# Hybrid decoder layer on eight cores: first transfers in halves and in sequence, constants multiplied meanwhile, feed-forward weights fetched by place

## The chip, the cores and the metric

The kernel runs as one program on the 8 cores of one Trainium2 chip. Each core works on one batch row and one of two interleaved halves of its tokens, with no exchange between cores. The metric is the device time of the slowest core in microseconds (us). Three runs of the kernel before gave a median of 1170.57 us (1170.48 to 1174.27).

## The reference, cut to what matters

```python
h = rmsnorm(x, norm_mix_g)                       # 1024 features
q, k, v, u, g = split(h @ w_in)                  # five projections to 512 columns
A = diff_attention(q, k, v, ...)                 # 4 heads, two softmax maps each, causal, ALiBi
u = causal_depthwise_conv(u, conv_w, conv_b)     # width 4
R = rg_lru(u, w_rg, b_rg, w_ig, b_ig, lru_L) * gelu(g)
x = x + concat(A, R) @ w_out
x = x + square(relu(rmsnorm(x, norm_mlp_g) @ w_up)) @ w_down      # 1024 -> 4096 -> 1024
y = rmsnorm(x, final_g)
```

Batch 4, 4096 tokens, model width 1024. The input x and all weights are float32 in HBM.

## The kernel before, in words

A core holds all 4096 positions of its batch row, transposed, in 8 chunks of 512 positions (`xb[c]`, 128 partitions by 8 by 512), and owns every second block of 128 positions (2048 in all). It computes keys, values and the recurrence for all positions, but queries, gate, output and feed-forward for its own.

Phase A, once per chunk c: `X[c % 2]` is fetched by GpSimd's DMA queue, which turns float32 into bf16 on the way. ScalarE squares it in two halves (`sq`, L761), TensorE sums the squares (`st`, L596), VectorE and GpSimd make the inverse roots (`ms` L912, `pw` L1212, `d4` L920), TensorE spreads them over the partitions (`bc`, L626) and ScalarE copies them to `RB` (L767). The projections are groups of 8 matmuls, named k, v, u (8 of 128x512, L603) and q, g (2 times 8 of 128x256, L651), each written as a half a and a half b, so that other work can stand between. Their weights come in float32 by SyncE's queue (`wst`, L1310), into memory that is free in the beginning: WK and later WG in the tile K, WV in V, WQ in RI, WU in LM. They are multiplied by the norm's gain and cast to bf16 into `WIN` in 8 pieces each, shared by VectorE (L905), ScalarE (L752) and GpSimd (L1206).

Beside it runs attention: 544 units of 256 keys and a pair of query blocks. A unit is 4 matmuls S (L706), one exponential on ScalarE (L814, or two of 256 columns, L810) and 4 matmuls O (L727). The recurrence of a chunk passes from VectorE (convolution, scan) to TensorE (gates, L657), ScalarE and GpSimd; once a chunk ScalarE does one square root and one gelu (`sg`, L797 and L799), for which it loads other tables.

Phase B: 18 sets of weights `WS` (2 halves each, GpSimd's queue, L1258) for the output projection and four times up and down, for each of two halves f of the own tokens. `WS[0]` lies where `WIN` of k and v lay, `WS[1]` where `WIN` of q and u lay. The residual x comes by `xr` (L1320), which waits until the recurrence of chunk 7 is finished.

No engine chooses at run time. A planner (`make_plan`) simulates the engines with written costs, priorities and dependences, and what it gives is a fixed order for each engine; each engine then runs its own list in that order, waiting on semaphores. A projection group or a group of phase B (a "filler") takes one of three PSUM banks `F` and gives it back when it has been read out. GpSimd's DMAs are issued in its own list, between its arithmetic, and SyncE's in its list.

At the very start GpSimd issues the transfer of `wgate_b`, writes constants and the zeros of QP (`places`), waits there for the four constants that SyncE fetches (`d_const`), and only then issues x of chunks 0 and 1.

Of the kernel before, what the change touches and what calls it, by code (L numbers as in the profile page):

```python
# [186 lines left out]
def make_plan():  # L187
# [11 lines left out]


    for g in range(5):
        P.add("SP", ("wst", g), 0.1, g, casts(WK) if g == WG else [])
        P.add("DQ", ("wsd", g), 10.0, (1, 2, 3, 5, 6)[g], [("wst", g)])
        for c8 in range(8):
            e = cast_engine(g, c8)
            P.add(e, ("wc", g, c8), {"DVE": 0.45, "ACT": 0.62, "POOL": 0.72}[e], -1, [("wsd", g)])

    for c in range(NC):
        gs = groups_of(c)
        P.add("POOL", ("x", c), 1.2, 0.2, [fin(g) for g in groups_of(c - 2)] if c >= 2 else [])  # L210
        P.add("DQ", ("xd", c), 10.0, 4 * c, [("x", c)])
        for hh in range(2):
            prev = ([("F", ("st", c), "a")] if hh else ([("F", ("st", c - 1), "b")] if c else []))
            P.add("ACT", ("sq", c, hh), 1.8, 1.4, [("xd", c)] + prev)
# [11 lines left out]
        for h in range(4):  # L226
            group(("k", c, h), 1.78, base, [("xd", c)] + casts(WK) + (bc if c or h > 1 else []))
            P.add("DVE", ("kev", c, h), 0.69, 0, [fin(("k", c, h)), ("rb", c)] + (casts(WK, WG) if c >= 4 else []),
                  give=("k", c, h))
        for s in range(4):  # L230
            group(("v", c, s), 1.78, base + 1, [("xd", c)] + casts(WV) + bc)
            P.add("ACT" if v_on_act(c) else "DVE", ("vev", c, s), 0.69, 0,
                  [fin(("v", c, s)), ("pw", c)] + (casts(WV) if c >= 4 else []), give=("v", c, s))
        for i in range(2):
            group(("q", c, i), 1.9, base + 2, [("xd", c)] + casts(WQ) + bc)
            P.add("DVE", ("qev", c, i), 0.69, 0, [fin(("q", c, i)), ("rb", c)], give=("q", c, i))
        for cg in range(4):
            m = 4 * c + cg
            two = [(mm // 4, mm % 4) for mm in ([m - 2] if m >= 2 else [])]
            group(("u", c, cg), 1.78, base + 3, [("xd", c)] + casts(WU) + bc + [("conv",) + t for t in two])  # L240
# [16 lines left out]
        for i in range(2):  # L257
            group(("g", c, i), 1.9, base + 4, [("xd", c)] + casts(WG) + bc + ([("mx", c - 1)] if c else []))
            P.add("DVE", ("gev", c, i), 0.69, 0, [fin(("g", c, i)), ("rb", c)] + ([("mx", c - 1)] if c else []),
                  give=("g", c, i))  # L260
# [4 lines left out]
    P.add("POOL", ("places", 0), 3.0, -0.5)  # L265
# [30 lines left out]
    for S in range(18):  # L296
        for part in range(2):
            P.add("POOL", ("ws", S, part), 1.2, 0.2,
                  [fin(g) for g in (set_groups(S - 2) if S >= 2 else groups_of(7))])
            P.add("DQ", ("wsd2", S, part), 10.0, 40 + S, [("ws", S, part)])  # L300
# [4 lines left out]
    for f in range(2):  # L305
        for tt in range(2):
            P.add("SP", ("xr", f, tt), 0.1, 0, lru_done if f == 0 else [("S", NU - 1), ("PV", NU - 1)])
            P.add("DQ", ("xrd", f, tt), 10.0, 39, [("xr", f, tt)])
# [74 lines left out]
def build_program(debug=False):  # L383
# [24 lines left out]
    with ExitStack() as es:  # L408
# [91 lines left out]
        def act_place(f, j, tt):  # L500
# [5 lines left out]
        d_x = [sem(f"d_x{i}") for i in range(2)]  # L506
        d_wst = [sem(f"d_wst{g}") for g in range(5)]
# [15 lines left out]
        s_wcp, s_pw, s_ucb, s_W, s_bx, s_mx, s_pt, s_hm, s_mpw, s_cpool = (sem(n) for n in (  # L523
            "s_wcp", "s_pw", "s_ucb", "s_W", "s_bx", "s_mx", "s_pt", "s_hm", "s_mpw", "s_cpool"))
# [8 lines left out]
        def casts_done(w, g):  # L533

            ks = [("wc", g, c8) for c8 in range(8)]
            w.wait_ge(s_wcd, upto([k for k in ks if cast_engine(g, k[2]) == "DVE"]))
            w.wait_ge(s_wca, upto([k for k in ks if cast_engine(g, k[2]) == "ACT"]))
            w.wait_ge(s_wcp, upto([k for k in ks if cast_engine(g, k[2]) == "POOL"]))

# [14 lines left out]
        def pe_program(e):  # L554
# [51 lines left out]
            def filler(g, half):  # L606
# [4 lines left out]
                if kind == "st":  # L611
                    c = g[1]
                    w.wait_ge(s_cpool, 1)
# [18 lines left out]
                elif kind in GROUPS:  # L632
                    c, x = g[1], g[2]
                    w.wait_ge(d_x[c % 2], 16 * (c // 2 + 1))
                    XC = X[c % 2]
                    if kind == "k":
                        casts_done(w, WK)
                        ins = eight(B[:], half, lambda j: WIN[WK][:, j, x * 128:(x + 1) * 128], lambda j: XC[:, j, :])
                    elif kind == "v":
                        casts_done(w, WV)  # L640
                        ins = eight(B[:], half, lambda j: XC[:, j, x * 128:(x + 1) * 128], lambda j: WIN[WV][:, j, :])
                    elif kind == "u":
                        casts_done(w, WU)
# [86 lines left out]

            for key in order["PE"]:
# [8 lines left out]
        def act_program(e):  # L740
# [9 lines left out]
            def weight(g, c8):  # L750
                w.wait_ge(d_wst[g], 16)
# [3 lines left out]
            def squares(c, hh):  # L755
                w.wait_ge(d_x[c % 2], 16 * (c // 2 + 1))
# [121 lines left out]
        def dve_program(e):  # L878
# [24 lines left out]
            def weight(g, c8):  # L903
                w.wait_ge(d_wst[g], 16)
# [270 lines left out]
        def pool_program(e):  # L1175
            w = Lane(e)
            e.dma_start(out=wgate_b[:], in_=wgate[:, :, :]).then_inc(d_gate, 16)
            e.memset(ones_bf[:], 1.0)
            e.memset(ones_f[:], 1.0)
            e.memset(onec[:], 1.0)  # L1180
            e.memset(qc[:], 0.25)
            e.memset(mhalf[:], -0.5).then_inc(s_cpool, 1)

            def chunk(c):
# [3 lines left out]
                e.dma_start(out=X[c % 2][:], in_=xb[c]).then_inc(d_x[c % 2], 16)  # L1188

            def places():  # L1190

                for i in range(NQP):
                    ins = e.memset(QP[i][:], 0.0)
# [9 lines left out]
            def weight(g, c8):  # L1203
                w.wait_ge(d_const, 64)
                w.wait_ge(d_wst[g], 16)
# [50 lines left out]
            def slices(Sx, part):  # L1256
                w.wait_ge(s_f, f_upto(set_groups(Sx - 2) if Sx >= 2 else groups_of(7)))
# [40 lines left out]
        def sp_program(e):  # L1298
# [148 lines left out]
```

## Time and profile before

| | |
|---|---|
| median of three runs | 1170.57 us |
| the profiled execution, its own time | 1171.39 us |
| its span on the slowest core (core 5) | 1169.4 us |
| spans of the eight cores | 1162.6 to 1169.4 us |
| TensorE (PE) busy | 1058.7 us, 91% |
| VectorE (DVE), ScalarE (ACT), GpSimd (POOL) busy | 52%, 53%, 20% |
| PE's longest wait | 29.3 us, for X of chunk 0 |

Busy times are of the core with the longest span. A matmul's end is modelled, so "busy" is not "at its peak"; start-to-start distances tell more. The own time of the profiled execution is 2.0 us above its span. The granted clock is a share of TensorE's full 2.4 GHz: 1.00 and 0.50 are its two levels.

### The profile page before, as it was taken

The numbers are of one execution on the slowest core, as the hardware profiler recorded it, in microseconds if no ns is written. First come the engines' busy times: TensorE is split into PE (matmuls) and PEld (weight loads), VectorE is DVE, ScalarE is ACT, GpSimd is POOL, SyncE is SP. The second block draws the span as 40 slices with busy tenths as digits, with TensorE's granted clock in tenths as the row PEclk, the third lists the DMA queues.
The fourth block names the chain that finished last, engine by engine and source line by source line (L and its number), as shares of the span: only waits on it lengthen the run. The fifth ranks groups of instructions, "written<-read, shape, count | busy, mean of one in ns | idle before, by whom it ended". The sixth has DMA issues, their size and how long they took to land.

```text
span 1169.2 us, 24280 instructions; the slowest of 8 cores (1162.6 to 1169.4 us)
## 1 busy us (share of the span) xinstructions
PE 1058.7 (91%) x8515; PEld 636.7 (54%) x8640; DVE 613.2 (52%) x1231; ACT 619.7 (53%) x924; POOL 234.4 (20%) x254
## 2 busy tenths in 40 slices
PE   0779798889999999999699999999999899999994
PEld 0355556666768768777577544444444344444441
DVE  1278869787756754657522434343447243433435
ACT  1355958879898998988989321211222221211221
POOL 2122525434123240232421200000003200000000
PEclk9799899989999999999899999999999899999997
DMA  9702020202020020000850755444446634444403
GB/s 235 215 1 38 2 37 1 38 2 38 2 38 3 2 38 2 2 2 2 133 157 2 190 84 84 76 73 73 73 73 141 148 57 83 77 73 73 72 2 143
DMA packets 9621, 75.51 MB, mean 65 GB/s; under 512 B 1184, under 2 KB 1568, under 8 KB 1696
## 3 DMA queue, kind: packets, MB, share of 16 engines
q0 software_dynamic: 6480, 46.40, 24.6%
q1 hardware_dynamic: 3024, 27.56, 6.7%
q8 instruction: 72, 1.18, 0.4%
q14 instruction: 45, 0.37, 0.1%
HBM read 111.97 MB, written 8.39 MB: 103 GB/s over the span
## 4 chain that ended last, share of the span: by engine, by line
PE 79%; issue 7%; DVE 6%; ACT 5%; DMA 2%; POOL 1%; DVEq 0%; ACTq 0%; SPq 0%; another core or an unknown queue 0%; POOLq 0%
PE F L603 51%; PE O L727 11%; PE S L706 9%; PE F L651 4%; DMA X<-xb 2%; PE F L596 1%; ACT PT L814 1%; PE F L630 1%; DVE UC L984 1%; DVE RI L1007 1%; PE F L657 1%; DVE OC L1036 1%; ACT L799 1%; PE F L626 0%; ACT SQ L761 0%
## 5 line engine op out<-in xcount | busy, mean ns | idle before, releaser
L814 ACT ACTIVATE PT<-S,BT 128x512 bf16<-128x512 f32 x512 | 321.4, 699 | 40.6 <-PE S L706 36.9
L727 PE MATMUL O<-V,PT 128*128 128x129 bf16 x2176 | 213.4, 222 | 27.2 <-ACT PT L814 14.2
L706 PE MATMUL S<-QP,K 128*128 128x128 bf16 x2176 | 212.0, 221 | 4.5 <-DVE QP L1022 1.9
L727 PEld LDWEIGHTS O<-V,PT 128*128 128x128 bf16 x2176 | 149.5, 98 | 73.8 <-issue 48.3
L850 ACT ACTIVATE AM<-R 128x512 bf16<-128x512 f32 x64 | 40.1, 629 | 238.1 <-DVE R L1088 204.5
L1088 DVE SCALAR_TENSOR_TENSOR R<-F,RBM 128x512 f32<-128x512 f32 x128 | 88.4, 691 | 136.2 <-PE F L603 135.9
L603 PE MATMUL F<-X,WIN 128*128 128x512 bf16 x476 | 125.8, 394 | 35.4 <-DMA X<-xb 27.8
L706 PEld LDWEIGHTS S<-QP,K 128*128 128x128 bf16 x2176 | 147.2, 99 | 18.9 <-issue 9.0
L603 PE MATMUL F<-AM,WS 128*128 128x512 bf16 x622 | 150.7, 379 | 1.9 <-DVE X L1096 0.3
L603 PE MATMUL F<-LM,WS 128*128 128x512 bf16 x620 | 151.3, 379 | 1.1
L603 PE MATMUL F<-V,WS 128*128 128x512 bf16 x503 | 111.8, 382 | 0.6 <-issue 0.2
L603 PE MATMUL F<-HM,WS 128*128 128x512 bf16 x500 | 110.9, 379 | 0.6
L603 PEld LDWEIGHTS F<-AM,WS 128*128 128x128 bf16 x640 | 61.2, 98 | 74.3 <-issue 5.7
L603 PEld LDWEIGHTS F<-LM,WS 128*128 128x128 bf16 x640 | 61.9, 98 | 72.7 <-issue 1.1
L1258 POOL DMA_DIRECT2D WS<-wml x36 | 19.8, 552 | 360.5 <-PE F L603 333.1
L603 PEld LDWEIGHTS F<-X,WIN 128*128 128x128 bf16 x512 | 47.7, 101 | 78.7 <-issue 42.4
L603 PEld LDWEIGHTS F<-V,WS 128*128 128x128 bf16 x512 | 50.5, 99 | 62.6 <-issue 3.1
L603 PEld LDWEIGHTS F<-HM,WS 128*128 128x128 bf16 x512 | 50.0, 98 | 60.5 <-issue 0.6
L984 DVE SCALAR_TENSOR_TENSOR UC<-UB,pv,UC 128x512 f32<-128x512 f32 x96 | 73.2, 763 | 8.4 <-issue 0.8
L850 ACT ACTIVATE LM<-R 128x512 bf16<-128x512 f32 x64 | 40.3, 630 | 70.1 <-DVE R L1088 70.1
L1096 DVE TENSOR_TENSOR K<-F,K 128x512 f32<-128x512 f32 x64 | 44.2, 691 | 61.8 <-PE F L603 57.9
L1096 DVE TENSOR_TENSOR X<-F,X 128x512 f32<-128x512 f32 x64 | 44.1, 691 | 61.6 <-PE F L603 58.5
(113 smaller groups left out, 1169.4 us busy)
## 6 DMA issues: line engine op xcount, KB each, us to landing
WS<-wml POOLq DMA_DIRECT2D x36, 1024.0 KB, 13.9
X<-xb POOLq DMA_DIRECT2D x8, 1024.0 KB, 8.8
K<-win SPq DMA_DIRECT2D x2, 2048.0 KB, 23.1
X<-xo SPq DMA_DIRECT2D x2, 2048.0 KB, 12.4
K<-xo SPq DMA_DIRECT2D x2, 2048.0 KB, 12.2
yT<-X SPq DMA_DIRECT2D x4, 1024.0 KB, 9.0
yT<-K SPq DMA_DIRECT2D x4, 1024.0 KB, 4.0
V<-win SPq DMA_DIRECT2D x1, 2048.0 KB, 24.2
```

What stands on the lines that cost most here:

```text
L596: ins = e.matmul(B[:, s:s + 1], lhsT=src[:, c0 + c, s * 128:(s + 1) * 128], rhs=ones_bf[:, 0:1], start=(half == "a" and s == 0 and c == 0) ...
L603: ins = e.matmul(B, lhsT=lhs(c), rhs=rhs(c), start=(c == 0), stop=(c == 7))
L630: ins = e.matmul(B[:], lhsT=ones_f[:], rhs=D4M[:].rearrange("p s t -> p (s t)"), start=True, stop=True)
L651: ins = e.matmul(B[:, y * 256:(y + 1) * 256], lhsT=WIN[wi][:, j, b0:b0 + 128], rhs=own(XC[:, j, :]), start=(j == 0), stop=(j == 7))
L706: ins = e.matmul(B[:, c0:c0 + 128], lhsT=kT, rhs=Qp[:, q0:q0 + 128], start=(x == 0 and m == 0), stop=(x == 1 and m == 1 and not is_diag(n)))
L727: ins = e.matmul(O[:, m, o0:o0 + 129], lhsT=Pt[:, p0:p0 + 128], rhs=V[:, kb, h, :], start=(u == 0 and x == 0), stop=(x == 1 and is_diag(n)))
L814: ins = e.activation(out=Pt[:], in_=B[:], func=AF.Exp, bias=BT[:, col:col + 1], scale=0.125)
L850: e.activation(out=act_place(f, n, tt), in_=R[q % NR][:], func=AF.Square).then_inc(s_upa, 1)
L984: ins = e.scalar_tensor_tensor(out=o[:], in0=u[:, 1 + k:513 + k], scalar=pcol(PC_CW + cg * 4 + k), in1=o[:], op0=ALU.mult, op1=ALU.add)
L1088: e.scalar_tensor_tensor(out=R[q % NR][:], in0=F[bank["up", f, k, tt, n]][:], scalar=0.0, in1=RBM[tt][:], op0=ALU.max, op1=ALU.mult).then_ ...
L1096: e.tensor_tensor(out=X1[f][:, tt, n, :], in0=F[bank["dn", f, k, tt, n]][:], in1=X1[f][:, tt, n, :], op=ALU.add).then_inc(s_dne, 1)
L1258: e.dma_start(out=WS[Sx % 2][:, 4 * part:4 * part + 4, :], in_=wml[Sx % 9][:, 4 * part:4 * part + 4, :]).then_inc(d_ws[Sx % 2], 16)
```

## The change

It has four parts.

1. The fetches of x and of the five `WIN` weights are cut into halves of 4 of the 8 blocks, each with a semaphore of its own. GpSimd issues x of chunk 0 first of all. The first weights (`wst` of WK) wait on SyncE until the first half of x has landed; x of chunk 1 waits until the first half of WK has landed; WV, WQ, WU and WG wait until the first half of x of chunk 1 has landed (WG also, as before, until WK is cast). Casts, squares and group halves a wait for their half alone (q and g for both).
2. GpSimd writes `ones_bf` first. The other constants and the transfer of `wgate_b` go into `places`, which now stands behind x of chunk 0.
3. TensorE multiplies `ones_bf` by itself, 240 matmuls of 128x128 into `S[2]`, before its list begins. Nothing reads the result.
4. The fetch of WS set 0 waits for the k and v groups of chunk 7, and of set 1 for its q and u groups, where both waited for all groups of chunk 7.

The costs, priorities and dependences of the planner are changed accordingly, and with them the order on all engines.

```diff
+NWARM = 240
...
+def set_before(S):
+    if S >= 2:
+        return set_groups(S - 2)
+    return [g for g in groups_of(7) if g[0] in ("kv", "qu")[S]]
...
     for g in range(5):
-        P.add("SP", ("wst", g), 0.1, g, casts(WK) if g == WG else [])
-        P.add("DQ", ("wsd", g), 10.0, (1, 2, 3, 5, 6)[g], [("wst", g)])
+        for q in range(2):
+            P.add("SP", ("wst", g, q), 0.1, g, (casts(WK) if g == WG else [("xd", 0, 0)] if g == WK else
+                  [("xd", 1, 0)]) + ([("wst", g - 1, 1)] if g and not q else [("wst", g, 0)] if q else []))
+            P.add("DQ", ("wsd", g, q), 3.6, (1, 3, 4, 5, 6)[g], [("wst", g, q)])
...
             for s in range(4):
-            group(("v", c, s), 1.78, base + 1, [("xd", c)] + casts(WV) + bc)
+            group(("v", c, s), 1.78, base + 1, sources(c, WV, 0) + bc, sources(c, WV, 1))
...
-    P.add("POOL", ("places", 0), 3.0, -0.5)
+    P.add("POOL", ("places", 0), 2.5, -1.5, [("x", 0, 1)])
...
# TensorE
+                    if kind in "qg":
+                        chunk_half(w, c, 0)
+                        chunk_half(w, c, 1)
+                        casts_done(w, wi)
+                    elif half == "a":
+                        chunk_half(w, c, 0)
+                        casts_done(w, wi, range(4))
+                    else:
+                        chunk_half(w, c, 1)
+                        casts_done(w, wi)
...
+            w.wait_ge(s_ones, 1)
+            for i in range(NWARM):
+                e.matmul(S[NS - 1][:, 0:128], lhsT=ones_bf[:], rhs=ones_bf[:], start=True, stop=True)
...
# ScalarE
             def squares(c, hh):
-                w.wait_ge(d_x[c % 2], 16 * (c // 2 + 1))
+                chunk_half(w, c, hh)
                 if hh:
                     w.wait_ge(s_sta, apos["st", c])
...
# GpSimd
-            e.dma_start(out=wgate_b[:], in_=wgate[:, :, :]).then_inc(d_gate, 16)
-            e.memset(ones_bf[:], 1.0)
+            e.memset(ones_bf[:], 1.0).then_inc(s_ones, 1)
...
-            def chunk(c):
+            def chunk(c, q):
                 if c >= 2:
                     w.wait_ge(s_f, f_upto(groups_of(c - 2)))
                     w.wait_ge(s_sq, count["sq", c - 2, 1])
-                e.dma_start(out=X[c % 2][:], in_=xb[c]).then_inc(d_x[c % 2], 16)
+                elif c:
+                    w.wait_ge(d_wst[WK][0], 16)
+                e.dma_start(out=X[c % 2][:, 4 * q:4 * q + 4, :],
+                            in_=xb[c][:, 4 * q:4 * q + 4, :]).then_inc(d_x[c % 2][q], 16)
...
             def slices(Sx, part):
-                w.wait_ge(s_f, f_upto(set_groups(Sx - 2) if Sx >= 2 else groups_of(7)))
+                w.wait_ge(s_f, f_upto(set_before(Sx)))
...
# SyncE
-                    g = a[0]
-                    if g == WG:
+                    g, q = a
+                    if g == WK:
+                        chunk_half(w, 0, 0)
+                    elif g == WG:
                         casts_done(w, WK)
-                    e.dma_start(out=stages[g], in_=win[g]).then_inc(d_wst[g], 16)
+                    else:
+                        chunk_half(w, 1, 0)
+                    e.dma_start(out=stages[g][:, 4 * q:4 * q + 4, :],
+                                in_=win[g][:, 4 * q:4 * q + 4, :]).then_inc(d_wst[g][q], 16)
```

How TensorE's list begins before (L603 with X,WIN is k or u, with WIN,X is v; L596 the sums of squares; L626 bc; L651 q; L706 the first attention scores):

```order
L603 MATMUL F<-X,WIN 128x512 x12
L596 MATMUL F<-ones_bf,SQ 128x1 x16
L603 MATMUL F<-X,WIN 128x512 x4
L596 MATMUL F<-ones_bf,SQ 128x1 x16
L626 MATMUL F<-D,ones_f 128x512
L603 MATMUL F<-X,WIN 128x512 x16
L603 MATMUL F<-WIN,X 128x512 x32
L651 MATMUL F<-X,WIN 128x256 x32
L706 MATMUL S<-QP,K 128x128 x12
```

And in the changed kernel (L617 sums of squares, L647 bc, L624 k, v and u, L677 q, L732 scores), where before the first score stand also three k groups of chunk 1 and two u halves of chunk 0:

```order
L760 MATMUL S<-ones_bf 128x128 x240
L617 MATMUL F<-ones_bf,SQ 128x1 x32
L624 MATMUL F<-X,WIN 128x512 x4
L647 MATMUL F<-D,ones_f 128x512
L624 MATMUL F<-X,WIN 128x512 x28
L617 MATMUL F<-ones_bf,SQ 128x1 x32
L624 MATMUL F<-WIN,X 128x512 x4
L647 MATMUL F<-D,ones_f 128x512
L624 MATMUL F<-WIN,X 128x512 x24
L624 MATMUL F<-X,WIN 128x512 x4
L624 MATMUL F<-WIN,X 128x512 x4
L624 MATMUL F<-X,WIN 128x512 x20
```

Behind these twelve rows come q (L677, 32 matmuls), 8 matmuls of u and then the first score. The sums of squares moved ahead of the first k group, and 32 matmuls of 128x512 (24 of k, 8 of u) moved ahead of attention.

GpSimd's list of the changed kernel behind the writing of `ones_bf`, with what each row waits for (RS<-SM is `pw`; `d_wst0a` is the first half of WK, `s_ms` the means of the squares):

```order
L1215 DMA X<-xb 128x2048 x2
L1220 MEMSET ones_f 128x128
L1221 MEMSET onec 128x1
L1222 MEMSET qc 128x1
L1223 MEMSET mhalf 128x4
L1224 DMA wgate_b<-wgate 128x1024
L1226 MEMSET QP 128x512 x3
L1229 MEMSET V 128x60 [waits d_const]
L1230 COPY V<-v1sb 128x4
L1245 TENSOR_TENSOR RS<-SM,mhalf 128x4 [waits s_ms,s_cpool]
L1239 TENSOR_SCALAR WIN<-K,pv 128x512 [waits d_wst0a]
L1215 DMA X<-xb 128x2048 x2
```

The second DMA row, x of chunk 1, moved behind `pw` of chunk 0 and one cast.

Further on, TensorE's list of before where the first group of phase B stands (WS0 is set 0; numbers are buffers):

```order
L706 MATMUL S1<-QP2,K 128x128 x4
L706 MATMUL S2<-QP2,K 128x128 x4
L727 MATMUL O<-V,PT5 128x129 x4
L727 MATMUL O<-V,PT0 128x129 x4
L706 MATMUL S0<-QP2,K 128x128 x4
L706 MATMUL S1<-QP2,K 128x128 x4
L706 MATMUL S2<-QP2,K 128x128 x4
L706 MATMUL S0<-QP2,K 128x128 x4
L706 MATMUL S1<-QP2,K 128x128 x4
L603 MATMUL F0<-AM,WS0 128x512 x4
```

And of the changed kernel:

```order
L683 MATMUL F1<-UCB1,wgate_b 128x512
L753 MATMUL O<-V,PT2 128x129 x4
L732 MATMUL S2<-QP0,K 128x128 x4
L753 MATMUL O<-V,PT3 128x129 x4
L732 MATMUL S0<-QP0,K 128x128 x4
L683 MATMUL F2<-UCB1,wgate_b 128x512
L624 MATMUL F0<-AM,WS0 128x512 x4
L753 MATMUL O<-V,PT4 128x129 x4
L732 MATMUL S1<-QP0,K 128x128 x4
L624 MATMUL F0<-LM,WS0 128x512 x4
```

The first group of phase B stands behind 451 finished units before and behind 412 now, right behind the last gates of chunk 7. The last root and gelu stand behind 444 exponentials before and 417 now. Until the last unit of attention, 84 matmuls that read WS stand in the list before, and 124 now.

## Rows read from the trace of the kernel before

**Rows 1.** Stretches of the run: us, busy of each engine, clock, DMA share, GB/s.

```profile
0.00:60.00 60.00, 23.64 (x118) 10.47 (x119) 9.56 (x22) 14.55 (x20) 10.32 (x25) 0.91 0.80 219
60.00:120.00 60.00, 52.33 (x412) 32.04 (x410) 47.84 (x127) 34.05 (x50) 14.84 (x19) 0.94 0.10 19
...
120.00:180.00 60.00, 52.12 (x427) 33.16 (x426) 45.14 (x105) 45.67 (x61) 25.11 (x21) 0.89 0.11 19
180.00:240.00 60.00, 50.93 (x541) 36.71 (x539) 50.38 (x108) 47.40 (x71) 26.62 (x22) 0.97 0.11 19
...
560.00:600.00 40.00, 30.31 (x383) 25.15 (x381) 13.97 (x22) 36.26 (x54) 13.21 (x11) 0.87 0.95 194
```

**Rows 2.** The chain that ended last, first 140 us: start, us, what.

```profile
2.43 7.92 DMA v1sb<-v
...
10.98 17.91 DMA X<-xb
...
29.35 5.01 PE F L603 x12
...
62.25 0.40 PE S L706 x4
...
64.21 0.47 PE S L706 x8
...
69.02 0.85 PE S L706 x8
...
78.55 7.77 PE F L603 x36
```

**Rows 3.** Instructions in order of time, the start: start, us, engine, line.

```profile
2.28 0.22 POOL L1178 MEMSET ones_bf<- 128x128 bf16 x1
...
18.01 1.80 POOL L1206 TENSOR_SCALAR WIN<-K,pv 128x512 bf16<-128x512 f32 x2 [5.96 <-DMA K<-win]
...
34.84 1.91 ACT L761 ACTIVATE SQ<-X 128x2048 bf16<-128x2048 bf16 x1 [3.96 <-PE F L596]
...
37.91 1.04 POOL L1212 TENSOR_TENSOR RS<-SM,mhalf 128x4 f32<-128x4 f32 x1 [18.11 <-DVE SM L912]
```

**Rows 4.** Stretches of the start, columns as in rows 1.

```profile
29.35:34.40 5.05, 5.05 (x20) 1.87 (x21) 0.00 (x0) 1.53 (x1) 0.00 (x0) 1.00 1.00 256
...
40.30:43.20 2.90, 2.04 (x2) 0.52 (x3) 0.02 (x1) 0.72 (x2) 0.45 (x1) 0.50 1.04 345
43.20:47.70 4.50, 4.48 (x11) 1.64 (x12) 2.45 (x5) 1.70 (x3) 1.50 (x3) 0.51 0.97 324
47.70:52.00 4.30, 4.30 (x21) 1.96 (x20) 2.57 (x5) 0.27 (x1) 0.00 (x0) 1.00 0.70 248
...
62.20:70.00 7.80, 5.40 (x75) 4.55 (x76) 4.55 (x19) 6.73 (x10) 0.71 (x1) 0.88 0.01 2
70.00:78.50 8.50, 6.45 (x65) 4.89 (x64) 5.93 (x23) 6.68 (x12) 3.14 (x4) 0.71 0.01 2
```

**Rows 5.** Transfers of the first 110 us: queues, then issues, KB each, us to landing.

```profile
q1 hardware_dynamic: 1296, 10.78, 29.7%
q0 software_dynamic: 516, 3.05, 18.0%
...
K<-win SPq DMA_DIRECT2D x2, 2048.0 KB, 23.8
...
V<-win SPq DMA_DIRECT2D x1, 2048.0 KB, 26.9
RI<-win SPq DMA_DIRECT2D x1, 2048.0 KB, 36.9
```

**Rows 6.** Transfers on the page: the same of the whole run.

```profile
X<-xb POOLq DMA_DIRECT2D x8, 1024.0 KB, 8.8
```

**Rows 7.** Instructions in order of time, around the last root and gelu.

```profile
566.81 1.28 ACT L797 ACT_TABLE_LOAD   x1
...
574.60 0.59 PE L727 MATMUL O<-V,PT 128*128 128x129 bf16 x4 [7.06 <-ACT PT L814]
```

More of the change, by code:

```diff
@@ L226, in make_plan @@
         for h in range(4):
-            group(("k", c, h), 1.78, base, [("xd", c)] + casts(WK) + (bc if c or h > 1 else []))
+            group(("k", c, h), 1.78, base, sources(c, WK, 0) + (bc if c or h > 1 else []), sources(c, WK, 1))
             P.add("DVE", ("kev", c, h), 0.69, 0, [fin(("k", c, h)), ("rb", c)] + (casts(WK, WG) if c >= 4 else []),
@@ L234, in make_plan @@
         for i in range(2):
-            group(("q", c, i), 1.9, base + 2, [("xd", c)] + casts(WQ) + bc)
+            group(("q", c, i), 1.9, base + 2, both(c, WQ) + bc)
             P.add("DVE", ("qev", c, i), 0.69, 0, [fin(("q", c, i)), ("rb", c)], give=("q", c, i))
@@ L239, in make_plan @@
             two = [(mm // 4, mm % 4) for mm in ([m - 2] if m >= 2 else [])]
-            group(("u", c, cg), 1.78, base + 3, [("xd", c)] + casts(WU) + bc + [("conv",) + t for t in two])
+            group(("u", c, cg), 1.78, base + 3, sources(c, WU, 0) + bc + [("conv",) + t for t in two], sources(c, WU, 1))
             P.add("DVE", ("uev", c, cg), 0.85, 0, [fin(("u", c, cg)), ("rb", c)] + [("conv",) + t for t in two],
@@ L257, in make_plan @@
         for i in range(2):
-            group(("g", c, i), 1.9, base + 4, [("xd", c)] + casts(WG) + bc + ([("mx", c - 1)] if c else []))
+            group(("g", c, i), 1.9, base + 4, both(c, WG) + bc + ([("mx", c - 1)] if c else []))
             P.add("DVE", ("gev", c, i), 0.69, 0, [fin(("g", c, i)), ("rb", c)] + ([("mx", c - 1)] if c else []),
@@ L298, in make_plan @@
             P.add("POOL", ("ws", S, part), 1.2, 0.2,
-                  [fin(g) for g in (set_groups(S - 2) if S >= 2 else groups_of(7))])
-            P.add("DQ", ("wsd2", S, part), 10.0, 40 + S, [("ws", S, part)])
+                  [fin(g) for g in set_before(S)])
+            P.add("DQ", ("wsd2", S, part), 7.5, 40 + S, [("ws", S, part)])
     def slices(S):
@@ L307, in make_plan @@
             P.add("SP", ("xr", f, tt), 0.1, 0, lru_done if f == 0 else [("S", NU - 1), ("PV", NU - 1)])
-            P.add("DQ", ("xrd", f, tt), 10.0, 39, [("xr", f, tt)])
+            P.add("DQ", ("xrd", f, tt), 7.5, 40.5 + 9 * f, [("xr", f, tt)])
             ps = [4 * f + 2 * tt, 4 * f + 2 * tt + 1]
@@ L505, in build_program @@
         d_const, d_y, d_gate = sem("d_const"), sem("d_y"), sem("d_gate")
-        d_x = [sem(f"d_x{i}") for i in range(2)]
-        d_wst = [sem(f"d_wst{g}") for g in range(5)]
+        d_x = [[sem(f"d_x{i}{q}") for q in "ab"] for i in range(2)]
+        d_wst = [[sem(f"d_wst{g}{q}") for q in "ab"] for g in range(5)]
         d_ws = [sem(f"d_ws{i}") for i in range(2)]
@@ L531, in f_upto, with casts_done @@
             return max(fpos[g] for g in groups)
-        def casts_done(w, g):
-            ks = [("wc", g, c8) for c8 in range(8)]
+        def casts_done(w, g, pieces=range(8)):
+            ks = [("wc", g, c8) for c8 in pieces]
             w.wait_ge(s_wcd, upto([k for k in ks if cast_engine(g, k[2]) == "DVE"]))
```

43 lines of the change are left out of this document (23 added, 20 removed).

## The prediction

> **What bounds the kernel now.** I read the stretches of the whole run first. From 0 to 60 us TensorE is busy for 23.6 us only, in the next three stretches for 52.3, 52.1 and 50.9 of 60, so 36.4 us and 24.6 us are idle there; the stretch from 560 to 600 has 9.7 us idle and a clock of 0.87 [rows 1]. TensorE's 1058.7 us busy of the page are most of the span, and the kernel's end is TensorE's: what counts is how much of its waiting and of its time at the low clock goes.
>
> Then the chain at the start, where the reader is to see three links: constants until 10.35, because GpSimd waits for them before it issues x; x from 10.98 to 28.89, 17.91 us; matmuls from 29.35, the first attention score at 62.25 [rows 2]. The third view, small stretches, shows the clock. From 29.35 to 34.40 the record says 1.00, but 12 matmuls of 128x512 take 5.01 us, 0.42 each, against 7.77 for 36, 0.216 each, at 78.55: they ran at 1.2 GHz, whatever the record says before its first change [rows 2, 4]. From 40.3 to 47.7 it says 0.50, after a gap with little in it; after 4.5 us of matmuls it is 1.00 [rows 4].
>
> Last the transfers. In the first 110 us the weights' queue took 29.7% of the 16 engines for 10.78 MB, so 2.1 MB (one set) take 6.4 us of all engines; the x queue took 18.0% for three x and `wgate_b` (3.25 times 1 MB written), so 6.1 us for an x [rows 5]. An x by itself takes 8.8 us to land [rows 6], so 2.7 us of it are none of its bytes.
>
> **The change, part by part.** All is reckoned against the profiled execution's own 1171.4 us, 0.8 above the median shown.
>
> The warm-up. `ones_bf` was written by 2.5 us behind a DMA issue that now comes later [rows 3]; I take 2. Eight S matmuls of 128x128 take 0.85 us at the low level and 0.47 at the high one, 0.106 and 0.059 each [rows 2]. With 4.5 us at the low level as from 43.2 [rows 4], 42 matmuls, and 198 times 0.059 behind, it is 16.2 us: it ends at 18.1. Bounds: 16 if it is all at the high level (14.2 us), 27.5 if all low (25.4 us). It computes nothing, and the sums of squares queue behind it.
>
> What queues there matters: ScalarE's second square waits for the first sum (1.91 us), as it did for PE at 34.84; then the second sum, `ms`, the root on GpSimd (1.04 us), one cast (0.9 us, half of 1.80) [rows 3], and only then does GpSimd issue x of chunk 1. From 18.1: sum 0.4, square 1.9 and handover, sum 0.5, `ms` 0.2, root 1.1, cast 0.9, issue 0.6: 23.8. x of chunk 0 (issued at 2, first half after 3.05 + 2.7 = 5.8 us at 8) and WK (first half about 14, second 17) are there before, and the k groups run from 23 to 31, beside the wait for what follows. The first half of x of chunk 1 lands at 23.8 + 5.8 = 29.6; then SyncE issues WV: 2.7 + 3.2 + 1 for the rest of x, first half at 36.5, and then a half each 3.2 us: WV 39.7, WQ 46.1, WU 49.3 and 52.5, WG 55.7 and 58.9.
>
> A rule speaks against this sequence. The Trainium skill ("DMA: Bandwidth & Descriptors", "Anatomy of one DMA") gives each DMA about 2.0 us that don't scale with size. By that the three links in series add some 6 us in which nothing flows, as an estimate from that page; by my rows it is 2.7 for each of three, and the sum above holds them. The trace agrees in kind: 8.8 against 6.1.
>
> From 37.4 (cast) TensorE has v (32 matmuls), three k groups of chunk 1 (24) and two u halves (8): 64 times 0.216 = 13.8 us, `bc` 0.9, q 32 halves of that width 3.5, and 2.2 us more because it begins at the low level after a gap. First score at 57.8 instead of 62.25: **-4.4 us**. Ahead of the old order by then: 32 matmuls, 6.9, two sums 0.8, `bc` of chunk 1 0.9: **-8.6 us**.
>
> From 62.2 to 78.5 TensorE was idle for 16.3 - 11.85 = 4.4 us, and clocks of 0.88 and 0.71 mean 1.9 + 4.9 us at the low level [rows 4], worth 3.4. Now u, k and g halves stand between these units. I take half of 7.8: **-4 us** (0 to -7.8).
>
> Fetch by place. The idle 9.7 us of the stretch from 560 hold one wait of 7.06 us for ScalarE's table loads, root and gelu [rows 1, 7], and 26% of 40 us at the low level, worth up to 5 more: 0 to -14.7. WS0 was issued behind the last g group; now it comes in time for three groups of phase B beside the root and gelu, 24 matmuls, 5.2 us. I take that, the row nearest to it: **-5.2 us**. More than three can't stand there: three banks are held until the residual x lands, and that still waits for the recurrence.
>
> Given back. From 60 to 240 VectorE is busy for 143.4 of 180 us and ScalarE for 127.1 [rows 1], and both have less lead than TensorE. **+2 us** (0 to +9, below).
>
> Costs at nothing: seven times one more x issue, 0.6 us each, on a GpSimd busy at 20%; the halves of weights on SyncE, idle there; constants moved behind x, done by 10 as before, needed at 21. Were GpSimd not free, 4 us at most.
>
> Sum: -4.4 - 8.6 - 4 - 5.2 + 2 = -20.2: own time 1151.2, against the median 1150.4. From ScalarE's side: the first exponential 4.4 earlier, three casts, two squares and a copy more done before it (1.9 + 3.8 + 0.6), so attention ends about 11 earlier; behind it stand 40 matmuls less, 8.6: -19.3. The two agree. I say **1150**.
>
> **Rivals.**
> - *All gaps close.* Warm-up all high (-2), both gaps filled in full (-3.8, -7 more than taken), nothing given back (-2): 1136. For it: the new order has work in each gap. Against: a fixed order seldom closes a gap wholly.
> - *The lead is given back.* VectorE's lead is 4.4 us and 3.4 for casts and key rows, 7.8 in all, against TensorE's 13. If VectorE, at 80% from 60 to 240, sets the pace, -5.2 and the -4 go: 1159. Against: the recurrence of chunk 0 also begins some 20 us sooner.
> - *The warm-up stays low.* It ends at 27.5, and every link behind it is 9.4 us later: 1159.5. For it: that level holds after each gap in rows 4. Against: it rose after 4.5 us of steady matmuls. The Trainium skill ("TensorE: Matmul & The Clock Gate", "Loop structure matters more than you think") calls long waits for DMAs between matmuls what makes TensorE cold; by that the warm-up's clock is lost again in the wait for WV, and the trace agrees with its 0.50 after the gap before 40.3. My sum has the low start in it either way.
> - *Fetch by place does nothing*, since the groups wait for something else: without the 5.2, 1155.
> - *Slower: the weights for g come late.* ScalarE's list has the first cast of WG ahead of the second exponential row, so attention waits for its landing. It lands at 55.7 by my chain; each us later costs one. For it: issued together, V took 26.9, WQ 36.9 and an x 17.91 us [rows 2, 5]. If x of chunk 1 takes those 17.9 and WV's first half 26.9/2, it lands at 75, which only uses up the gain; it decides from 78, and with halves at 4.8 us instead of 3.2 it comes at 84: 1177. Against: with fewer bytes in flight nothing supports these times.
>
> **How the numbers follow.** Forecast, 1142 to 1158: 0.55. All gaps close 0.14, given back 0.14, warm-up low 0.07, place without effect 0.05, slower 0.05. A tenth of the chance lies on each side of 1138 and 1162. A difference below 0.5%, 5.9 us, can't be told from none here, so faster means below 1164.7: all but the last rival and the outer parts of two, 0.90; same 0.06; slower 0.04.
>
> **What would show it.** Warm-up's last matmul at 18 (27 if low). The second square after it, x of chunk 1 issued near 24, DMA engines idle between about 18 and 25. WV's first half at 36 to 37; first score near 58. TensorE's idle time from 60 to 80 halved. Three groups reading WS near the last root and gelu, and a wait there of 2 instead of 7 us. WG landed by 59 and ScalarE not waiting for it. The prediction is wrong if the first score comes after 64, if the stretch from 60 to 240 has more idle time than 24.6 us, or if the stretch after the last k groups of chunk 7 still shows the 7 us.

## The result, and the profile after

The changed kernel takes 1158.12 us (median of four runs, 1157.24 to 1160.42) against 1170.81 beside it: ratio 0.9888, 95% interval 0.9864 to 0.9912. That is 12.7 us faster, inside the stated range of 1138 to 1162; forecast were 20.4 us. It lies just above the forecast's inner interval of 1142 to 1158, and the rival "the lead is given back" (1159) is nearer to it than the forecast itself (1150). The profiled execution has an own time of 1157.24 and a span of 1156.2 us (core 2; the cores lie between 1144.7 and 1156.2). In the series of the experiments some executions had cores with a lower granted clock; all medians below are of runs in which all eight cores kept theirs.

The chain that ended last, first 62 us of the changed kernel: start, us, what. It answers to [rows 2].

```profile
2.44 12.27 DMA v1sb<-v
...
14.84 1.28 ACT L774
...
16.82 1.81 ACT SQ L791
...
19.40 1.92 ACT SQ L791
...
22.50 0.97 POOL RS L1245
...
24.29 7.20 DMA X<-xb
31.55 7.27 DMA V<-win
...
44.17 10.09 PE F L624 x44
...
61.33 0.40 PE S L732 x4
```

The reader sees the links that the prediction named, x of chunk 1 issued at 24.3 and WV at 31.55, and one that it did not: the small constants, fetched beside x of chunk 0, landed at 14.7 instead of 10.35 and held ScalarE's first square, which stands behind three small operations on them. The first score came at 61.33, 0.9 us earlier than before. Two of the experiments have the same start, and there it came at 61.64 and 62.75, so this 0.9 is known to about a microsecond.

Stretches of the changed kernel: us, busy of PE, PEld, DVE, ACT and POOL, clock, DMA share, GB/s. The first is that of the 240 matmuls, the second lies in the wait behind them, the next two lie around the start of the v groups, and the last four answer to [rows 1].

```profile
1.40:16.30 14.90, 14.83 (x240) 14.66 (x240) 0.73 (x4) 1.45 (x2) 3.88 (x12) 1.00 0.91 152
20.00:25.00 5.00, 0.72 (x17) 0.80 (x19) 2.19 (x5) 1.92 (x2) 2.49 (x4) 0.62 0.08 33
34.50:41.00 6.50, 1.12 (x34) 1.08 (x34) 2.77 (x5) 2.63 (x2) 1.79 (x2) 0.79 0.97 318
41.00:45.00 4.00, 4.00 (x8) 1.52 (x8) 0.49 (x1) 0.73 (x2) 0.98 (x1) 0.50 1.03 348
...
0.00:60.00 60.00, 45.35 (x429) 30.37 (x433) 14.80 (x32) 20.79 (x26) 14.65 (x31) 0.89 0.81 220
60.00:120.00 60.00, 55.30 (x517) 36.72 (x524) 52.41 (x161) 45.07 (x69) 15.90 (x20) 1.00 0.11 20
120.00:180.00 60.00, 47.78 (x431) 31.72 (x435) 48.99 (x101) 43.15 (x62) 26.09 (x23) 0.90 0.10 19
180.00:240.00 60.00, 52.18 (x451) 33.45 (x457) 42.80 (x83) 40.47 (x59) 23.28 (x21) 0.93 0.10 19
```

The warm-up took 14.8 us, 0.062 each in the mean. The record says 1.00 all through it, but, as with the first matmuls of the kernel before, it is not to be trusted ahead of its first change: in the first three microseconds the trace counts 10, 13 and 14 matmuls, in the next four 21 or 22 each. So the low level held for about 3 us on this core (about 5 on the core shown of the kernel with 440 matmuls, below) and the high one for the rest. The clock fell again in the wait behind the warm-up (0.62 from 20 to 25 us), before the first k group, and was 0.50 once more from 41 to 45, when the v groups begin after a wait. From 60 to 120 us idle time fell from 7.7 to 4.7 us and the clock rose from 0.94 to 1.00; from 120 to 240 idle time rose from 17.0 to 20.0, and from 240 to 480 from 5.2 to 10.3 (9.0 in the kernel without the 240 matmuls).

The last root and gelu of the changed kernel, TensorE's wait and the rows ahead of it (compare [rows 7], 7.06):

```profile
547.82 1.03 PE L624 MATMUL F<-AM,WS 128*128 128x512 bf16 x4
548.68 1.03 PE L624 MATMUL F<-LM,WS 128*128 128x512 bf16 x4
553.72 0.59 PE L753 MATMUL O<-V,PT 128*128 128x129 bf16 x4 [4.01 <-ACT PT L844]
```

SyncE's transfer of the residual for the second half f waits for the last unit of attention and so marks its end. Before:

```profile
649.22 0.80 SPq L1320 DMA_DIRECT2D K<-xo  x2
```

And in the changed kernel:

```profile
650.08 0.80 SPq L1358 DMA_DIRECT2D K<-xo  x2
```

Attention ends no earlier than before. The gain lies behind it, in two pieces. From this mark to the first transfer of the output it is 235.6 us before and 226.0 in the changed kernel, on each of the eight cores; 8.6 of the 9.6 are the 40 matmuls of phase B that now run inside attention. From there to the first output of the second half f it is 264.0 to 265.6 us before and 259.7 to 262.5 in the changed kernel (265.6 and 261.4 on the two cores shown). Neither the change nor the prediction speaks of this second stretch. What differs in it is one place in TensorE's order. Before, TensorE spreads the inverse roots of the residual's norm (`D4M`) ahead of the first matmuls of the up projection, and waits for them:

```profile
919.25 0.54 PE L596 MATMUL F<-ones_bf,SQX 128*128 128x1 bf16 x16 [2.95 <-ACT SQX L829]
922.24 2.05 PE L630 MATMUL F<-D4M,ones_f 128*128 128x512 f32 x2 [2.46 <-DVE D4M L1112]
```

In the changed kernel 16 matmuls of the up projection stand in that wait (the trace has 15 of them):

```profile
910.47 0.54 PE L617 MATMUL F<-ones_bf,SQX 128*128 128x1 bf16 x16 [2.95 <-ACT SQX L859]
911.09 5.08 PE L624 MATMUL F<-V,WS 128*128 128x512 bf16 x15
916.01 1.02 PE L651 MATMUL F<-D4M,ones_f 128*128 128x512 f32 x2
```

The clock was 0.74 and 0.77 from 918 to 925 and 932 before, and 0.75 and 0.95 from 909 to 915 and 920 in the changed kernel. So 4.2 of the 13.0 us by which the last output begins earlier came from a swap that the planner made as a by-product. It parts the kernels cleanly: the stretch is 264.0 to 265.6 us on every core of the three kernels that have the old start, and 259.7 to 262.7 on every core of the eleven that have the new one. No run moves this place by itself.

### The profile page after: what moved, and what is told of

Its sections match the earlier page's. It is cut to its first block, busy times and chain, and to the rows that moved or that the text cites. A ratio compares the mean times of both kernels' runs of the same rounds, so it can differ in the third digit from the quotient of the medians.

```text
span 1156.2 us, 24824 instructions; the slowest of 8 cores (1144.7 to 1156.2 us)
## 1 busy us (share of the span) xinstructions
PE 1073.2 (93%) x8756; PEld 650.2 (56%) x8880; DVE 608.0 (53%) x1231; ACT 620.2 (54%) x924; POOL 238.9 (21%) x262
## 4 chain that ended last, share of the span: by engine, by line
PE 76%; issue 6%; ACT 6%; DVE 5%; DMA 5%; POOL 1%; DVEq 0%; ACTq 0%; SPq 0%; POOLq 0%
PE F L624 50%; PE O L753 10%; PE S L732 9%; PE F L677 4%; DMA X<-xb 2%; ACT PT L844 1%; DMA v1sb<-v 1%; PE F L617 1%; DMA X<-xo 1%; ACT SQ L791 1%; DVE UC L1014 1%; ACT L829 1%; PE F L651 1%; DMA V<-win 1%; PE F L647 1%
## 5 line engine op out<-in xcount | busy, mean ns | idle before, releaser
L753 PE MATMUL O<-V,PT 128*128 128x129 bf16 x2176 | 211.3, 221 | 19.2 <-ACT PT L844 11.9
L732 PE MATMUL S<-QP,K 128*128 128x128 bf16 x2176 | 211.0, 221 | 3.5 <-ACT PT L844 1.3
L732 PEld LDWEIGHTS S<-QP,K 128*128 128x128 bf16 x2176 | 146.7, 99 | 18.9 <-issue 8.9
L624 PE MATMUL F<-LM,WS 128*128 128x512 bf16 x621 | 153.2, 380 | 1.1
L624 PE MATMUL F<-AM,WS 128*128 128x512 bf16 x619 | 151.9, 380 | 1.8 <-issue 0.4
L624 PE MATMUL F<-X,WIN 128*128 128x512 bf16 x478 | 121.4, 384 | 10.7 <-DVE K L959 3.5
L624 PE MATMUL F<-HM,WS 128*128 128x512 bf16 x501 | 112.4, 379 | 0.7
L624 PE MATMUL F<-V,WS 128*128 128x512 bf16 x503 | 112.4, 383 | 0.5
L624 PEld LDWEIGHTS F<-LM,WS 128*128 128x128 bf16 x640 | 62.0, 98 | 72.4 <-issue 1.7
L624 PEld LDWEIGHTS F<-AM,WS 128*128 128x128 bf16 x640 | 61.3, 98 | 73.2 <-issue 4.9
L624 PEld LDWEIGHTS F<-V,WS 128*128 128x128 bf16 x512 | 50.3, 98 | 61.9 <-issue 2.9
L624 PEld LDWEIGHTS F<-HM,WS 128*128 128x128 bf16 x512 | 49.9, 98 | 60.7 <-issue 1.7
L624 PEld LDWEIGHTS F<-X,WIN 128*128 128x128 bf16 x512 | 47.2, 99 | 54.3 <-issue 14.1
## 6 DMA issues: line engine op xcount, KB each, us to landing
X<-xo SPq DMA_DIRECT2D x2, 2048.0 KB, 12.7
```

What stands on the lines that cost most here:

```text
L624: ins = e.matmul(B, lhsT=lhs(c), rhs=rhs(c), start=(c == 0), stop=(c == 7))
L732: ins = e.matmul(B[:, c0:c0 + 128], lhsT=kT, rhs=Qp[:, q0:q0 + 128], start=(x == 0 and m == 0), stop=(x == 1 and m == 1 and not is_diag(n)))
L753: ins = e.matmul(O[:, m, o0:o0 + 129], lhsT=Pt[:, p0:p0 + 128], rhs=V[:, kb, h, :], start=(u == 0 and x == 0), stop=(x == 1 and is_diag(n)))
```

## The experiments

All are against the changed kernel (1158.1) unless said otherwise.

**Without the 240 matmuls.**

```diff
-            w.wait_ge(s_ones, 1)
-            for i in range(NWARM):
-                e.matmul(S[NS - 1][:, 0:128], lhsT=ones_bf[:], rhs=ones_bf[:], start=True, stop=True)
```

> The changed kernel without the 240 matmuls at the start, order of everything else the same. In the profile of the changed kernel they end at 16.2 us and the first square, which waits for the constants landed at 14.8, ends only at 18.6: so the warm-up delays nothing. Theory A (it gives nothing either, since the low level comes back in the gaps): within 1 us of 1158.1, the k groups of chunk 0 as slow as now. Rival B (it keeps the clock up for the first k groups, or slows x by its own instruction fetches): 2 to 4 us slower if it kept the clock, 1 to 3 faster if it was in x's way, seen as x landing earlier than 11.5.

Measured: 1157.5 (1156.4 to 1158.4). First score at 60.80; TensorE's busy time from 60 to 120 us is 55.9 us against 55.3. The warm-up is worth nothing that these runs can tell. Theory A holds within a microsecond. Rival B's other sign is there, but no larger than executions differ: the first half of x had landed at 10.4 us, against 11.6 in the changed kernel, and 10.9 and 10.7 in the next two experiments, which have the warm-up.

**Without the fetch by place.**

```diff
 def set_before(S):
     if S >= 2:
         return set_groups(S - 2)
-    return [g for g in groups_of(7) if g[0] in ("kv", "qu")[S]]
+    return groups_of(7)
```

> The changed kernel, but both first sets of phase B wait for all groups of chunk 7 again, in the program and in the planner. Theory A (the start itself brought almost nothing by unit 444 of attention, the gain of 12.7 us is the 40 matmuls of phase B more inside attention and what follows): 6 to 10 us slower than the changed kernel, 1164 to 1168. Rival B (the gain is the start's): within 2 us of 1158.

Measured: 1160.9 (1159.4 to 1162.4), so the place gives 2.7 us, and the start with its order 10 to 11. The changed kernel's executions (1157.2 to 1160.4) overlap with these, so the total alone is weak evidence. The traces are firmer: from the end of attention to the first output it is 228.8 us here on each of the eight cores, and 226.0 with the place. Neither expectation: mine of 6 to 10 was wrong, and so was "within 2". TensorE's wait at the last root and gelu is 6.8 us again, after three short ones of 1.6 together, which the changed kernel lacks:

```profile
543.13 0.39 PE L753 MATMUL O<-V,PT 128*128 128x129 bf16 x4 [0.41 <-ACT PT L844]
544.29 0.39 PE L753 MATMUL O<-V,PT 128*128 128x129 bf16 x4 [0.54 <-ACT PT L844]
545.57 0.39 PE L753 MATMUL O<-V,PT 128*128 128x129 bf16 x4 [0.66 <-ACT PT L844]
554.39 0.59 PE L753 MATMUL O<-V,PT 128*128 128x129 bf16 x4 [6.84 <-ACT PT L844]
```

**The planner's costs of the late x halves.**

```diff
-            P.add("DQ", ("xd", c, hh), 3.6 if c or hh else 6.0, ...)
+            P.add("DQ", ("xd", c, hh), (3.6 if hh else 7.0) if c >= 2 else 3.6 if c or hh else 6.0, ...)
-            P.add("DQ", ("xrd", f, tt), 7.5, ...)
+            P.add("DQ", ("xrd", f, tt), 10.0, ...)
```

> The changed kernel with three numbers of the planner as measured: the first half of x from chunk 2 on 7.0 instead of 3.6, the residual x 10.0 instead of 7.5. Only the orders change. Theory A (TensorE's lead is given back from 120 us on because squares and sums are placed for a landing in 3.6 us, and a half takes 6.6 us: 156.8, 200.3 and 392.7 are on the chain that ended last): 3 to 8 us faster than the changed kernel, no x transfer after 60 us on the chain. Rival B (VectorE and ScalarE set the pace from 60 to 240 whatever the order): within 2 us of 1158, the idle time of TensorE from 120 to 240 stays near 20 us.

Measured: 1154.3 (three executions, 1153.0 to 1156.0), 3.8 us faster, and the transfers of x after 60 us are gone from the chain. In the changed kernel they stand on it:

```profile
156.80 6.56 DMA X<-xb
200.27 6.58 DMA X<-xb
392.65 6.15 DMA X<-xb
566.00 9.87 DMA X<-xo
```

That looked like theory A. The experiment with one other cost (below) took it back.

**The fetch by place alone, on the kernel before.**

```diff
+def set_before(S):
+    if S >= 2:
+        return set_groups(S - 2)
+    return [g for g in groups_of(7) if g[0] in ("kv", "qu")[S]]
...
-                  [fin(g) for g in (set_groups(S - 2) if S >= 2 else groups_of(7))])
+                  [fin(g) for g in set_before(S)])
...
-                w.wait_ge(s_f, f_upto(set_groups(Sx - 2) if Sx >= 2 else groups_of(7)))
+                w.wait_ge(s_f, f_upto(set_before(Sx)))
```

> The kernel before with the fetch by place alone, start as before. Theory A (place is most of the gain): 5 to 9 us faster than before, 1162 to 1166. Rival B (place needs the lead of the start to have anything to fill with): within 2 us of 1170.8.

Measured: 1167.3 against 1171.4 beside it, 4.1 us, between the two expectations. It does not need the lead of the start.

**Squares ahead of the constants' operations** (and no warm-up).

```diff
         def act_program(e):
             w = Lane(e)
-            w.wait_ge(d_const, 64)
-            w.wait_ge(s_cpool, 1)
-            e.activation(out=c1[:], in_=pcol(PC_L, 4), func=AF.Exp, scale=-1.0).then_inc(s_cact, 1)
-            ...
-            for key in order["ACT"]:
+            for n, key in enumerate(order["ACT"]):
+                if n == 1:
+                    constants()      # the lines taken out above
```

> The changed kernel without the 240 matmuls, and with ScalarE's three small operations on constants moved behind its first square, so that the square starts when the first half of x lands (near 11) and not when the constants have landed (14.8). Order of the rest as in the changed kernel. Theory (my first score came 3.5 us late because the constants, fetched beside x, landed at 14.8 and held the first square): first square at 11, second near 14, x of chunk 1 issued near 19 instead of 24.3, first score at 57 to 58 instead of 61.3; the time 2 to 4 us below the changed kernel. Rival (the chain goes through other things, such as the casts of the first weights or the landing of the last ones, or the lead is given back later): first score after 60, or first score early and the time within 1.5 us of the kernel without the warm-up, 1157.5.

Measured: 1153.8, 3.7 us below the kernel without the warm-up. Its chain:

```profile
2.45 11.75 DMA v1sb<-v
...
15.29 1.92 ACT SQ L781
...
18.39 0.42 POOL RS L1246
19.45 1.35 POOL WIN L1240
20.80 7.18 DMA X<-xb
28.04 7.77 DMA V<-win
...
57.27 1.73 PE F L624 x8
59.00 0.25 PE S L732 x4
```

The first square stood at 11.7 now, but the second still at 15.3, behind the constants, which land at 14.2. x of chunk 1 is issued at 20.8 and not at 19, the first score comes at 58.85, 2.0 us earlier than without this edit (60.80), and the time falls by 3.7. The first score came a microsecond later than the theory said, and the time fell a little more, 4.3 us below the changed kernel where it had 2 to 4. The order is the same, so 1.7 of the 3.7 us lie behind the first score; where, is not shown.

**Both together.** The edit above and the planner's costs of the third experiment.

> The same, and with it the planner's costs of the late x halves (7.0) and of the residual (10.0). The costs alone gave 1154.3. If the two gains are of different places and add: 1150 to 1152. If the start's lead is lost in the waits between 120 and 480 us anyway: 1153 to 1155.

Measured: 1152.0 (1151.2 to 1152.6), by its number at the edge of the first expectation. Together they are 1.8 us better than the early square alone, where the costs alone had given 3.8: less than additive, and not nothing.

**One cost nudged, as a measure of chance.**

```diff
-            P.add("DVE", ("kev", c, h), 0.69, ...)
+            P.add("DVE", ("kev", c, h), 0.70, ...)
```

> The changed kernel with one cost of the planner, the reading out of a key group, at 0.70 instead of 0.69 us: as right or wrong as before, but the order on all engines falls out otherwise. It tells how much of a difference of 4 us between two orders is chance. Theory (the late x halves explain the 3.8 us): within 1.5 us of 1158.1. Rival (orders scatter by some us whatever the costs): 3 us or more away on either side.

Measured: 1153.8 (1152.8 to 1154.2), 4.3 us faster, with x transfers still on the chain at 153.78 and 389.71. The rival holds: one other order is as far away as the planner's true costs were. It is a near neighbour, not another order on all engines. Run on both costs, the planner gives lists that differ in 10 of TensorE's 2064 places, 2 of ScalarE's and 4 of VectorE's, and in none of GpSimd's and SyncE's; the costs of the third experiment changed 1214 of TensorE's. Where the 4.3 us come from can be seen. Until 122 us the two profiles agree to 0.2 us. The changed kernel behind that, TensorE:

```profile
125.15 0.39 PE L753 MATMUL O<-V,PT 128*128 128x129 bf16 x4 [0.27 <-ACT PT L844]
128.99 1.48 PE L624 MATMUL F<-X,WIN 128*128 128x512 bf16 x3 [3.45 <-DVE K L959]
130.27 1.91 PE L624 MATMUL F<-WIN,X 128*128 128x512 bf16 x4
131.98 1.91 PE L624 MATMUL F<-X,WIN 128*128 128x512 bf16 x4
```

The nudged one:

```profile
124.89 1.03 PE L624 MATMUL F<-WIN,X 128*128 128x512 bf16 x4
125.75 0.39 PE L753 MATMUL O<-V,PT 128*128 128x129 bf16 x4
125.98 1.03 PE L624 MATMUL F<-WIN,X 128*128 128x512 bf16 x4
128.79 1.02 PE L624 MATMUL F<-X,WIN 128*128 128x512 bf16 x4 [1.78 <-DVE K L959]
129.65 1.03 PE L624 MATMUL F<-WIN,X 128*128 128x512 bf16 x4
```

Two halves of v stand in the gap, so that it is 1.78 us and not 3.45, and four matmuls behind it take 1.03 us and not 1.91: the clock did not fall. With the same 24 projection matmuls done since the gap's start, TensorE reaches the next gate matmul (L683) at 132.24 instead of 136.34, 4.1 us earlier. What TensorE waits for in the gap is VectorE, which reads out a key group (L959) and is busy 3.78 of the 4 us in both kernels. Stretches of 4 us in the changed kernel:

```profile
124.00:128.00 4.00, 1.27 (x15) 0.81 (x13) 3.78 (x6) 1.00 (x2) 1.47 (x2) 0.87 0.00 0
128.00:132.00 4.00, 3.01 (x8) 1.19 (x10) 3.79 (x9) 0.00 (x0) 0.61 (x1) 0.50 0.00 0
132.00:136.00 4.00, 4.00 (x16) 1.69 (x15) 2.05 (x9) 0.69 (x1) 0.41 (x1) 0.77 0.00 0
```

and in the nudged one:

```profile
124.00:128.00 4.00, 3.01 (x26) 1.59 (x23) 3.78 (x6) 1.87 (x3) 1.65 (x2) 1.00 0.00 0
128.00:132.00 4.00, 3.21 (x15) 1.50 (x16) 3.79 (x11) 0.00 (x0) 0.61 (x1) 1.00 0.00 0
132.00:136.00 4.00, 4.00 (x20) 1.63 (x18) 3.30 (x10) 2.74 (x5) 2.54 (x2) 1.00 0.01 4
```

**440 matmuls instead of 240.**

```diff
-NWARM = 240
+NWARM = 440
```

> The changed kernel with 440 matmuls at the start instead of 240, so that they end near 27 instead of 16.2 and the first sum of squares comes some 8 us later. Theory A (what the start loses or gains arrives at the end whole, since TensorE is the bound): 6 to 9 us slower, 1164 to 1167, first score near 69. Rival B (the lead of the start is given back between 120 and 560 us, where ScalarE and the order set the pace): 0 to 3 us slower.

Measured: 1170.0 (1168.1 to 1172.0), 11.9 us slower, more than my 6 to 9. The matmuls end at 28.8, x of chunk 1 is issued at 34.2 instead of 24.3, and the first score comes at 70.61, 9.3 us later. Rival B falls: a shift of the start, in an unchanged order, arrives at the end whole, here even with 2.6 us on top.

**The cost at 0.68.**

> The changed kernel with the planner's cost of reading out a key group at 0.68 instead of 0.69. At 0.70 it took 1153.8, 4.3 us less than the changed kernel, with 37 lines of difference in TensorE's order. If orders scatter by chance: anywhere from 1153 to 1162. If the changed kernel's order was an unlucky one: again 1153 to 1155.

Measured: 1157.4 (1156.1 to 1157.6). This says nothing on how orders scatter, for it is no other order. Run on 0.68, the planner gives the same list for every engine as on 0.69, and the same PSUM banks, so this is the changed kernel once more. Its trace has the same gap, TensorE waiting for the same readout with the v halves behind it:

```profile
129.62 1.86 PE L624 MATMUL F<-X,WIN 128*128 128x512 bf16 x4 [3.06 <-DVE K L959]
```

What it gives is a second series of one program: 1158.1 and 1157.4, and 1157.5 for its eight executions together. Against that the nudge at 0.70 is worth 3.7 us and the place 3.3. Whether the changed kernel's order is an unlucky one stays open: two orders near each other were measured, 1157.5 and 1153.8.

**The cost at 0.70 in the kernel before.**

> The kernel before with the same cost at 0.70. It tells whether the 12.7 us between the two kernels carry as much chance on the other side. If the kernel before scatters alike: 2 us or more away from 1171.5, either way. If its order is robust: within 1 us.

Measured: 1172.5 against 1171.2 beside it; ratio 1.001 (0.9999 to 1.0021). That is 1.3 us, between the two expectations, and an interval that holds 1. It says little on chance in the kernel before, for the nudge changes next to nothing there: one half group of v moves behind two entries of attention, 3 of TensorE's 2064 places and 2 of VectorE's.

**Early square and nudge.**

> The changed kernel without the 240 matmuls, the three constants' operations behind the first square, and the cost at 0.70. Early squares gave 3.6 us against the kernel without the matmuls, the cost 4.3 us; they act at different places (the start, and the work of chunk 1 near 130 us). If both add: 1149 to 1151. If the second only removes a wait that the first removes too: 1153.

Measured: 1151.1, ratio to the kernel before 0.9828 (0.9805 to 0.9850). The best of all that ran, 20 us below the kernel before and 7.0 below the changed one. The two add for the greater part: 3.7 and 4.3 apart, 6.4 together against 1157.5, at the upper edge of my 1149 to 1151. The same nudge is worth 2.7 us here on top of the early square (1153.8 to 1151.1), where it gave 4.3 on the changed kernel.

**Without the place, at cost 0.70.**

> The changed kernel at cost 0.70, with both first sets of phase B waiting for all groups of chunk 7. With the changed kernel's own cost this took 2.7 us more (1160.9 against 1158.1); I had taken 5.2. If the fetch by place is worth what its gap shows, 2 to 4 us more than 1153.8: 1156 to 1158. If the 2.7 was chance of the order: within 1 us of 1153.8 or over 1160.

Measured: 1159.4 (1158.9 to 1159.8), so here the place is worth 5.6 us (1153.8 with it), more than my 2 to 4. With the changed kernel's own cost it was 2.7, on the kernel before 4.1. Its size hangs on the order around it; its sign did not in three. The stretch from the end of attention to the first output is again 228.8 us without the place and 226.0 with it, so 2.8 us are common to both pairs; the rest of the 5.6 lies inside attention. Read the other way, the nudge without the place is worth 1.5 us (1160.9 to 1159.4).

## Why the prediction came out as it did

The direction and the range held. Of the mechanism, the start that passes to the end and the earlier work of phase B are what the runs showed; the gap at the last root and gelu was shortened, not filled. The size was off by 7.7 us (6.9 from the sum for the profiled execution, 20.2 against 13.3), and it would have been further off without a gain that the prediction does not have. That part is luck.

- *First score, -4.4: this term was mis-sized; it was -0.9.* The warm-up ended at 16.2, not 18.1, since it began at 1.4 and held the low level for about 3 us, not 4.5; x of chunk 1 was issued at 24.3, forecast 23.8. But a half of x then took 7.2 us to land, where I had half the engines' time of a whole x plus 2.7, 5.8; WV's half took 7.3, not 6.9; and v began 2.2 us behind its landing at 38.8, not 0.9. Together 3.6. The Trainium skill's 2.0 us that don't scale with size ("DMA: Bandwidth & Descriptors", "Anatomy of one DMA") is stated for transfers on GpSimd's queue, and the prediction took it for SyncE's weights too. From v to the first score it was 20.35 us, forecast 20.4, the low clock at its start included (0.50 from 41 to 45).
- *The path to x of chunk 1 was right for a wrong reason.* I had it run through the warm-up. It ran through the constants, which I had put down at nothing ("done by 10 as before"): they landed at 14.7. The kernel without the 240 matmuls shows that TensorE did not hold it: the first square starts at 15.9 there, behind constants landed at 14.0, and at 16.7 with them. The experiment with the square moved shows that the constants did. The first half of x landed by 11.6, not 8.
- *Ahead of the old order, -8.6: held as a count.* The 32 matmuls, two sums of squares and one `bc` do stand ahead of the first score, and the 440 matmuls show that such a shift is not lost. The start without the place brought 10.6 (1171.4 to 1160.9), which looks like this term and 0.9, but about 4 of it came from the next one.
- *A term that was not in the sum: -4.2.* It is the wait for `D4M` in the norm of the second half f, 2.46 us, and the low clock behind it. Without it the time would have been about 1162, at the end of the stated range.
- *The gap from 62 to 78.5, -4, and the lead given back, +2: mis-sized together.* Less 0.9, 8.6, 2.7 and 4.2, the 13.3 us below the 1171.4 of the kernel before leave +3.1 for the two, forecast -2. The gap itself closed as forecast or better: from 60 to 80 idle time fell from 5.1 to 1.6 us and the clock rose from 0.83 to 1.00. So if it gave its 4, some 7 were given back, an estimate from that remainder, inside the stated 0 to +9 and far from +2. Part of it is 3.1 us more idle time from 120 to 240, and part lies where I had not looked, from 240 to 480, with about 4 to 5 more. About 4 is the one gap at 125 us with the clock's fall behind it. That is a wait for VectorE, the engine that the rival "the lead is given back" names. Its price of 1159 came within a microsecond, but its cause, VectorE setting the pace from 60 to 240, is not shown: the nudged order has the same load on VectorE at that gap and is 4.3 us faster.
- *Fetch by place, -5.2: mis-sized in this order, 2.7.* The wait fell from 6.8 to 4.0 us and not to 2, because the three groups stand before it rather than in it: the last half reading WS runs at 548.68, the wait begins at 549.7. In another order it was 5.6.
- *ScalarE's side, "attention ends about 11 earlier": wrong.* It ended 0.9 us later. The other half of that sum, 8.6 us less behind attention, held (9.6). The agreement with the first sum was chance. In the third experiment attention ended at 639.35, 10.7 us earlier, for a gain of 3.8. The end follows TensorE's idle and slow time, not attention's end.
- *The rivals.* The warm-up did not stay at the low level. The rule of the Trainium skill on gaps ("TensorE: Matmul & The Clock Gate", "Loop structure matters more than you think") was borne out sooner than I had it: the warm-up's clock was lost already in the waits for ScalarE's squares, before the first k group (0.62 from 20 to 25 us), and again in the wait for WV; without the 240 matmuls the time is 1157.5. Late weights for g did not hold attention: GpSimd cast its last piece of them at 60.41, before the first exponential at 62.10. The rival in which all gaps close took 7 us more out of the gap at 560, where its own bound of 14.7 leaves 9.5; nothing hangs on it.
- *The signs of being wrong.* The first score did not come after 64, and the last wait was 4.0 us and not 7. The third, more idle time from 60 to 240 than 24.6 us, stood at its edge: 24.7, of which records missing from this trace may be some tenths. It is the sign that points at the term that was off.

What stays open: how much of the 3.8 us of the late x costs is their truth and how much chance. With the early square they gave 1.8, less than the nudge gave on either kernel (4.3 and 2.7).

## What to carry to other kernels

Where a planner fixes the order, one swap can cost as much as a real edit: run the kernel with a meaningless change of one cost before a difference of some microseconds is given a cause, and first compare the lists, since such a change can leave them as they are. Follow the gain stage by stage to the end: almost a third of this one came from a stage that the change was not meant to touch. With the order unchanged, shifts of the first score by +9.3 and -2.0 us came to +11.9 and -3.7 at the end, so small constants fetched beside the first large transfer deserve a look at what stands behind them on each engine. The warm-up that ended in a wait was worth nothing here; the filler placed in a gap kept both the time and the clock.

## What the runs showed of the hardware

- A transfer of 1 KB (`v1sb`, 128 rows of 8 bytes) took 12.3 us beside the two halves of x of chunk 0, and 7.9 beside the weights in [rows 2].
- A half of x (0.5 MB written) took 7.2 us at 24.3, when WK's last bytes were gone, and 6.15 to 6.58 later by itself, against 8.8 for a whole x [rows 6]: halving took 2.2 to 2.7 us off, not the 3.05 that I had taken.
- A gap of 3.45 us of TensorE at 125 us was followed by 0.50; one of 1.78 us at 127 by 1.00.
- The first matmuls of the changed kernel ran at the low level while the record says 1.00: 10, 13 and 14 matmuls of 128x128 in the first three microseconds, 21 or 22 in each of the next four.
